# Weight slots loaded by twos, in rows of 16 KiB, from slot 80 instead of slot 112

## The diff under test

The slots by twos begin at the first slot of `xv` (80) instead of the first of `w_up` (112). The host packs `xv` and `xo` into the array of doubles, two slots side by side in a row of 16 KiB for each partition. `place_slots` is unchanged, but slots 80 to 111 now go through its branch for twos.

```diff
-DOUBLE_FROM, DOUBLE_TO = FIRST["w_up"], len(SLOTS) - 2
+DOUBLE_FROM, DOUBLE_TO = FIRST["xv"], len(SLOTS) - 2
 NEIGHBOURS = [(b, b + 1) for b in range(0, RING, 2)] + [LRU_LENT, H_LENT, (TMP_LENT, CTX_LENT), GLA_FREED]
...
     ff = np.stack([shared[name][i] for name, i in SLOTS[DOUBLE_FROM:]])
-    del shared["w_up"], shared["w_down"]
+    for name in ("xv", "xo", "w_up", "w_down"):
+        del shared[name]
```

## What the kernel has to compute

```python
def reference(x, mem, ...):                       # one layer
    h = rmsnorm(x, norm_mix_pre)
    ...                                           # token mixer: h @ w_in, attention, GLA, RG-LRU
    x = x + rmsnorm(mixed @ w_out, norm_mix_post)
    h = rmsnorm(x, norm_x_pre)
    memn = rmsnorm(mem, norm_mem)
    # 4 heads of 512, 256 memory tokens
    p = softmax((h @ xq) (memn @ xk)^T * 512 ** -0.5)
    x = x + rmsnorm((p (memn @ xv)) @ xo, norm_x_post)
    h = rmsnorm(x, norm_ff_pre)
    ff = square(relu(h @ w_up)) @ w_down          # hidden size 8192
    return x + rmsnorm(ff, norm_ff_post)
```

## Where the time went without the edit

| | |
|---|---|
| median of the runs | 660.61 us |
| profiled execution, its own time | 661.92 us |
| its span | 659.9 us |
| PE busy | 594.3 us (90%) |
| hardware DMA queue, share of 16 engines | 93.5% |
| moved | 262.36 MB, mean 398 GB/s |
| `ring<-in_xv`, 1024 KB: issue to landing | 20.7 us |
| `gla_area<-in_xo`, 1024 KB: issue to landing | 12.4 us |
| `ring<-in_doubles`, 2048 KB: issue to landing | 47.9 us |
| `out<-x_rows`, 256 KB: issue to landing | 2.1 us |

### One profiled run, no edit

One profiled execution on the slowest core, in us unless ns is written; L12 is line 12 of the kernel. 1 busy time (PEld: TensorE's weight loads), 2 busy tenths in 40 slices (PEclk: granted clock), 3 DMA queues, 4 the chain that ended last, 5 costly groups with the idle time before them and its releaser, 6 DMA issues.

```text
span 659.9 us, 6411 instructions; the slowest of 8 cores (603.6 to 660.0 us)
## 1 busy us (share of the span) xinstructions
PE 594.3 (90%) x2822; PEld 275.1 (42%) x2822; DVE 109.9 (17%) x194; ACT 90.5 (14%) x153; POOL 6.0 (1%) x16
## 2 busy tenths in 40 slices
PE   8999999999998999999998999998778687777865
PEld 6778344588433334475533333332122222222222
DVE  5382736301303001121100100000000000000001
ACT  2115545111306021100001100000000000000000
POOL 0010000000000000000000000000000000000000
PEclk9999999999999999999999799999999999999999
DMA  7999992998799999999999999999999999999993
GB/s 313 423 420 374 421 421 104 422 419 312 276 399 420 422 421 421 420 420 421 417 406 429 428 427 428 428 428 427 429 427 428 427 429 428 429 427 427 428 424 134
DMA packets 28155, 262.36 MB, mean 398 GB/s; under 512 B 3160, under 2 KB 3168, under 8 KB 5088
## 3 DMA queue, kind: packets, MB, share of 16 engines
q1 hardware_dynamic: 27072, 257.23, 93.5%
q0 software_dynamic: 1056, 4.73, 1.8%
HBM read 261.41 MB, written 0.53 MB: 397 GB/s over the span
## 4 chain that ended last, share of the span: by engine, by line
PE 67%; DMA 28%; another core or an unknown queue 2%; ACT 2%; DVE 0%; issue 0%; POOLq 0%; DVEq 0%; POOL 0%
PE ps L538 28%; DMA ring<-in_doubles 21%; PE ps L547 11%; DMA h_all<-in_doubles 7%; PE ps L581 4%; PE ps L648 4%; PE ps L847 2%; PE ps L830 2%; PE ps L711 2%; PE ps L634 2%; PE ps L713 2%; PE ps L560 1%; PE ps L641 1%; PE ps L781 1%; PE ps L622 1%
## 5 line engine op out<-in xcount | busy, mean ns | idle before, releaser
L547 PE MATMUL ps<-ring,gla_area 128*64 128x512 f32 x440 | 99.1, 596 | 13.3 <-DMA ring<-in_doubles 9.7
L538 PE MATMUL ps<-ring,h 128*64 128x512 f32 x400 | 92.8, 607 | 13.9 <-DMA ring<-in_doubles 13.7
L538 PE MATMUL ps<-ring,gla_area 128*64 128x512 f32 x272 | 61.9, 597 | 6.1 <-DMA ring<-in_doubles 5.4
L547 PEld LDWEIGHTS ps<-ring,gla_area 128*64 128x64 f32 x440 | 30.8, 137 | 75.2 <-issue 53.7
L538 PEld LDWEIGHTS ps<-ring,h 128*64 128x64 f32 x400 | 28.7, 139 | 72.5 <-issue 61.3
L1425 DVE TENSOR_SCALAR stage<-ps,stat 128x512 f32<-128x512 f32 x8 | 6.0, 750 | 241.7 <-PE ps L538 241.7
L1137 ACT ACTIVATE gla_area<-ps 128x512 f32<-128x512 f32 x8 | 4.8, 598 | 253.3 <-PE ps L560 253.3
L538 PEld LDWEIGHTS ps<-ring,gla_area 128*64 128x64 f32 x272 | 19.1, 136 | 41.3 <-issue 36.2
L538 PE MATMUL ps<-gla_area,h 128*64 128x512 f32 x128 | 29.1, 596 | 4.9 <-DMA gla_area<-in_doubles 4.9
L538 PE MATMUL ps<-ring,h_all 128*64 128x512 f32 x128 | 28.1, 595 | 0.0
L648 PE MATMUL ps<-ring,h_all 128*128 128x512 f32 x64 | 27.8, 592 | 0.0
(11 more groups left out here) (243 smaller groups left out, 518.7 us busy)
## 6 DMA issues: line engine op xcount, KB each, us to landing
ring<-in_doubles SPq DMA_DIRECT2D x40, 2048.0 KB, 47.9
ring<-in_w_in SPq DMA_DIRECT2D x31, 1024.0 KB, 13.5
gla_area<-in_doubles SPq DMA_DIRECT2D x12, 2048.0 KB, 46.7
ring<-in_xv SPq DMA_DIRECT2D x13, 1024.0 KB, 20.7
ring<-in_w_out SPq DMA_DIRECT2D x12, 1024.0 KB, 13.7
ring<-in_xq SPq DMA_DIRECT2D x12, 1024.0 KB, 11.2
ring<-in_xk SPq DMA_DIRECT2D x12, 1024.0 KB, 18.7
h_all<-in_doubles SPq DMA_DIRECT2D x6, 2048.0 KB, 44.2
```

Of the source, the lines that this page charges most:

```text
L538: mm = pe.matmul(ps[c * TOK:(c + 1) * TOK, bank, :], rows(kk), slot(s)[:, HALF * kk + c, :], start=start and kk == 0, stop=stop and kk == ...
L547: mm = pe.matmul(ps[c * TOK:(c + 1) * TOK, Y_BANK[k] + b, :], rows, slot(s)[:, HALF * b + c, :], start=start, stop=stop, tile_position=(0, ...
```

## Expected

The prediction took the DMA stream of weights to set the end. A 2.8 us later landing of slot 107 less 1.4 us regained up to slot 113 gave +1.4 us: 662.0 us, between 659.6 and 664.0.

## Measured

The kernel now needs 0.74% more time.

The changed kernel takes 666.34 us (median of 4 runs, 664.6 to 666.87) against 660.68 us before: ratio 1.0074, 95% interval 1.006 to 1.0088. It is slower by 0.74%, where no change was forecast, and lies outside the forecast range of 659.6 to 664.0 us. In the profiled executions the spans of the four working cores go from a mean of 659.2 us to one of 663.5 us. Core 4 is shown throughout, as for the kernel before; its span grew least, by 2.6 us (660.0 to 662.6), those of cores 0, 2 and 6 by 4.0, 5.0 and 5.6 us.

A forecast was written before the change was run, and what follows sets the result against it.

The forecast's parts named there:

- What limits, and the place: Weight stream sets the end; TensorE waits for no weight until 414 us; slots 106 and 107 wait for 89 used slots.
- What a pause of the queue costs: At slots 106 and 107, issued about 320.0 us: 107 lands at 326.4 us, 2.8 us later than before.
- The way back to the full stream: From the landing of slot 107 up to slot 113: 16.1 us before, 14.7 with the change, 1.4 us regained.
- The way to slower: Engines run dry one after another from 315 us, counts of slots 98 to 105 add theirs: 3 us, 663.6 us; slower 0.32.
- The gain of long rows: 32 slots go at 428 GB/s instead of 421, 2.45 us each instead of 2.49, 1.2 us in all.
- the forecast's best case: The queue holds enough at 320 us, so only the gains stay: 658.5 us; faster by over 0.3% had chance 0.12.

## Looking back

### Why the prediction was wrong

**The cause of the outcome.** The changed kernel takes 666.34 us against 660.68. Loads by twos need two free neighbouring buffers, so two single buffers lie idle while the output weights of the cross attention (`xo`) stream in (one belongs to no pair, the neighbour of the other comes free too late), and slots 106 and 107 wait for 89 used slots instead of 87 and 88. TensorE reaches 88 used slots at about 309.6 us and the 89th only at 319.1, since the context product lies between. The loads that went out just ahead of that hole now go out behind it, and the DMA engines, which set the end, run short of work: 175 GB/s over 317 to 320 us on core 4, where 429 was the rate. Shown by two runs. With this one count raised in the kernel before, and nothing else, it takes 664.90 us (4.2 us more). With the two idle buffers used for two single loads in the changed kernel, which brings the count of 106 and 107 back to 88, it takes 660.42 us, and all of the loss is gone.

**What limits, and the place: right.** The forecast said that the DMA stream sets the end and that TensorE's waits on it begin near 414 us. That held (413.6 us after the change), and TensorE's path up to there is unchanged. It also named the very count (slots 106 and 107 on 89) and the time of the issue (320.0 us forecast, 319.25 measured on core 4).

**What a pause of the queue costs: the step that failed.** The forecast had slot 107 land 2.8 us later than before: 1.5 us of start and 4.9 us of transfer after the issue, 6.4 us together. The load took 8.1 us, 1.7 us more. On core 4 slots 106 and 107 landed at 319.25 + 8.1 = 327.35 us, where before 107 landed at 310.13 + 13.4 = 323.53 us: 3.8 us later, and 4.3 us later measured from TensorE, which in the changed run was 0.5 us ahead. On cores 0, 2 and 6 it landed 3.2, 5.8 and 6.0 us later; the mean of the four is 4.7 us. Two things are mis-sized in the term. The start is longer than the 1.5 us taken from a lone store of 256 KB: with only the count of 106 raised, where the queue was empty, a load of 1 MiB issued at 320.78 us landed 4.8 us later, of which its transfer is 2.4 us at 428 GB/s. And the queue before the hole was not as the forecast had it: slots 104 and 105, forecast to land at 317.5 us, landed at 320.8, since 290 to 310 us already ran short of issued loads (362 and 365 GB/s). The engines do not stop together, either: with only the count of 106 raised the rate fell from 426 GB/s to 229 at 316 us, although the last load landed at 318.9 us, and it was back at 418 only 2.2 us after the new issue at 320.8. "DMA: Bandwidth & Descriptors" in the Trainium skill, section "Anatomy of one DMA", which is on loads issued by GpSimd, puts the fixed cost of one at about 2.0 us, most of it between the last byte and the semaphore. For the loads of SyncE here the split is another: with only the count of 106 raised the last bytes moved up to 318.2 us and the load counted as landed at 318.9, 0.7 us later, and the first bytes came 0.9 us after the new issue. By that page's fit a lone 2 MiB load would take 6.8 us, an estimate; this trace has 8.1 for one that SyncE issued while another was still landing.

**The way back to the full stream: missed too.** The forecast let the kernel before need 16.1 us from the landing of 107 to that of 113, and the changed one 14.7. Before, it was 330.07 + 9.9 - 323.53 = 16.4 us. After, it was 327.84 + 15.7 - 327.35 = 16.2 us. So of the 1.4 us that were to come back, 0.2 came in these landings on core 4, and none in the mean of the four cores, where 113 landed 4.8 us later than before. The interval that was too long is the first, 6.4 us from the landing of 107 to that of 109; the next two took 4.8 and 4.9 us, as forecast. Why is not shown; it would fit engines that are out of step with each other. In the bytes the return shows: 326 to 345 us run at 429 GB/s instead of 408.

**The way to slower was named, and priced too low.** The forecast named as its strongest way to slower that the engines run dry one after another from 315 us on and that the tighter counts of slots 98 to 105 add theirs, 3 us in all. The first part is what happened, and the kernel lost 5.7 us. The second part was given nothing in the sum. With these counts alone raised in the kernel before, it took 662.74 us (2.0 us more), at 381 GB/s over 300 to 310 us where 424 was the rate. They do not add to the loss of the one count, since the hole at 310 to 319 us swallows them: all counts raised together, in rows of 8 KiB, gave 664.86 us, no more than the one count alone.

**The gain of long rows: real in the rate, lost in the time.** The rate over 240 to 285 us rose from 421 to 427 GB/s, near the 428 forecast. (32 slots at 0.04 us each are 1.3 us, not the 1.2 us that the forecast gave; the figure was not part of its sum.) In the changed kernel it only brings the engines sooner to the hole. Even with the hole closed, the kernel took 660.42 us, a ratio of 0.9991 (0.9982 to 1.0001), where the forecast's best case said 658.5; that run still had 390 GB/s over 290 to 300 us, behind the wait for the attention scores.

Still open: the change (1.0074) and the same waits with rows of 8 KiB (1.0058) are 1.5 us apart in their medians, with intervals that overlap. So 4.2 of the 5.7 us are shown for the one count, and the rest is not assigned.

### What to carry to other kernels

Before loads are joined by twos, count what look-ahead is left where the consumer frees buffers slowest: an order of issues that is one or two counts tighter can push a load behind a long stretch that frees nothing, and cost most of that load's transfer (here 4.2 us for 2 MiB, which take 4.9 us at 428 GB/s). Buffers that fit no pair should go on taking single loads. When the end is set by a stream, price a pause from the rate in short stretches (last full microsecond to first full microsecond), not from landing times: the last landing here came 3 us after the rate had begun to fall.

### What the runs showed of the hardware

- A queue that runs dry costs more than the time without bytes: with only the count of 106 raised, on core 4, the rate fell in three steps (229, 115, 8 GB/s in successive microseconds) from 3 us before the last landing, and needed 2.2 us from the new issue to return to 418 GB/s.
- A thin queue moves less while the engines' records show them busy: over 300 to 310 us their busy share stayed at 0.99 in the changed kernel while the rate was 365 GB/s; with the same rows and a fuller queue (the two idle buffers in use), at a share of 1.02, it was 433. The busy share alone doesn't show such a loss.
- A load issued by SyncE into an empty queue moved its first bytes 0.9 us after the issue (320.78 to 321.7 us), and the last load ahead of it counted as landed 0.7 us after its last bytes (318.2 to 318.9 us).
